# Blocks of a gated delta rule over memory on two DMA queues, and the substitution steps one place earlier: one core of a Trainium2

## The chip, the cores and the metric

The kernel runs on 1 core of one Trainium2 chip, as one launch. The metric is the device time in microseconds (us) of the whole launch; the engines named below are PE (TensorE), DVE (VectorE), ACT (ScalarE), POOL (GpSimd) and SP (SyncE, which here only issues DMAs). ACT computes, and its instruction stream can issue DMAs too.

## What is computed

One inference step of a small diffusion trunk with two layers on 128 context tokens and 512 latent tokens, model width 1024. Each layer is a half-step SwiGLU block, a token mixer, and another half-step SwiGLU block. The mixer of layer 0 runs retention (4 heads) beside a bidirectional gated delta rule (4 heads); the mixer of layer 1 is grouped-query attention. The part that matters here is the delta rule's triangular solve, for both scan directions (forward and backward):

```python
m = jnp.where(strict, jnp.einsum('bhncd,bhnsd->bhncs', kbc, kc) * decay, 0.0)
a_mat = m + jnp.eye(CHUNK)
sol = triangular_solve(a_mat, rhs, left_side=True, lower=True, unit_diagonal=True)
```

and the retention beside it, `scores = q k^T * decay; o = scores v + (q decayed) state`. All of it is float32.

## The kernel before

Every engine's instruction stream is written out by hand, in program order, and semaphores tie the streams together. An engine that waits holds everything behind it in its own stream. The SwiGLU blocks and the projections (the matmuls of line 330) come before and after the mixer; the change lies in the mixer of layer 0, some 80 us out of the launch.

The kernel takes the delta rule in 5 tiles of 128 tokens, 4 heads and 2 directions. `dve_prep` (L1426) writes the decayed key products into `gn`, 20 signals of `prep_out` in all. The triangular matrices of 128 x 128 are solved from their 32 x 32 diagonal blocks upwards. These diagonal blocks (20 matrices x 4 blocks, two directions) lie on different partitions, and the solve wants one block per partition: `sp_blocks_in` (L1443) writes them to a scratch tensor in memory, `scr_n`, with 8 DMAs (L1449, one for each direction d and block row b), waits until all 8 have landed, and reads them back into `blocks` with 8 more (L1453). Each moves 80 KB in runs of 32 elements (128 B), so 640 runs. The one semaphore `scr_in` counts 16 for each DMA: 128 after the outward ones, 256 when the blocks are in.

`dve_solve_steps` (L1460) then does forward substitution on all 80 partitions at once and both directions in one instruction: step k is a product (L1474) and a sum (L1478) of (31-k) x k elements in each direction, each one waiting for the one before it, k = 1 to 30.

DVE does these steps between the retention's own work. `dve_ret` runs over RET_UNITS = 10 units m (2 head pairs x 5 tiles). In each it multiplies two score matrices by the decay (`sc`, L1315), which PE waits for, and behind it come the steps from SOLVE_AT[m-2] up to, not including, SOLVE_AT[m-1], from m = 2 on. So unit 2 has steps 1 to 4, unit 3 steps 5 to 8, and so on, unit 9 steps 28 to 30.

ACT's stream at this place is `act_prep` (the exponentials), `act_values` (L1246), `act_ret_out` (the states `sro` at L1270 and, once PE has ended each head pair, L1274 and L1275), `act_k_turn`, `act_blocks_turn`. `act_values` copies 10 turned tiles u = 0 to 9 from 4 PSUM banks back to SBUF (L1250) as PE delivers them (`pe_values`, L1229); PE may turn tile u only when copy u-4 is done (`vt_out`). After tile 4 PE turns the retention keys (L1243), for which it waits for `prep_out` 20; DVE makes `kdt` (L1298) from them. `pe_ret` (L1324) starts when all 10 copies are done and `kdt` is ready: states (L1329), scores of units 0 and 1 (L1342), the state's part of the output (L1358), and then output matmuls (L1362) and scores in turn.

Of the kernel before, what the change touches and what calls it, by code (L numbers as in the profile page):

```python
# [84 lines left out]
def bass_hybrid_step(nc, ins, outs):  # L85
    with ExitStack() as ctx:
# [3 lines left out]
        def sem(name):  # L90
            return ctx.enter_context(nc.semaphore(name))

        def at(name, shape, offset, dt=F32):

            size = 2 if dt == BF16 else 4
            for n in shape[1:]:
                size *= n
            assert offset + size <= top, (name, offset + size)
            return nc.alloc_sbuf_tensor_at(name, shape, dt, offset=offset)
# [803 lines left out]
        def over_h(name, shape, offset, dt=F32):  # L903
# [9 lines left out]
        sc = [[at(f"sc{s}{m}", [P, NLAT], o_t + (2 * s + m) * 2048) for m in range(2)] for s in range(2)]  # L913
        kdt = at("kdt", [P, 2, 256], o_t + 8192)
        RET_UNITS = 2 * TT
        SOLVE_AT = (1, 5, 9, 13, 17, 21, 25, 28, 31)

        gn = at("gn", [P, 5 * GH, 2, 2, P], o_w + WB)
        blocks = at("blocks", [80, 2, 32, 32], o_w)
# [17 lines left out]
        prep_mm, e_ready, prep_out, scr_in, sub_mul, sub_add, yt_ready, nd_in, xa_zero, xd_in = (sem(n) for n in (  # L937
            "prep_mm", "e_ready", "prep_out", "scr_in", "sub_mul", "sub_add", "yt_ready", "nd_in", "xa_zero", "xd_in"))
# [5 lines left out]
        scr_n = nc.dram_tensor("scr_n", (2, P, 5 * GH * 32), F32, kind="Internal").ap()  # L944
# [299 lines left out]
                    mm.then_inc(kc_mm, 1)  # L1244

        def act_values(act):  # L1246
            for u in range(2 * TT):
                tile, b = (RV0, u) if u < TT else (GV0, u - TT)
                act.wait_ge(vt_mm, u + 1)
                nc.scalar.copy(proj[:, tile:tile + 4, b * P:(b + 1) * P],  # L1250
                               ps[:, 4 + u % 4, :].rearrange("p (h n) -> p h n", h=4)).then_inc(vt_out, 1)
# [25 lines left out]
        def score_bank(s, m):  # L1277

            return (1 + s, 5 * s)[m % 2]
# [9 lines left out]
        def dve_strip_diagonal(dve, h):  # L1289
            dve.wait_ge(strip_exp, h + 1)  # L1290
            nc.vector.tensor_tensor(strip[h][:, 384:512], strip[h][:, 384:512], ident[:, :], ALU.add).then_inc(strip_ready, 1)

        def dve_ret(dve):
            dve.wait_ge(krf_ready, 2)
            dve.wait_ge(kc_mm, 1)
            for d in range(2):
                for h in range(RH):
                    kd = nc.vector.tensor_scalar(kdt[:, d, h * RDK:(h + 1) * RDK], ps[:, 3, h * RDK:(h + 1) * RDK],  # L1298
                                                 kr_fac[:, 4 * d + h:4 * d + h + 1], None, ALU.mult)
            kd.then_inc(kdt_ready, 1)  # L1300
            for t in range(2):
                for d in range(2):
                    dve.wait_ge(qd_exp, 2 * t + d + 1)
                    nc.vector.tensor_tensor(qd[:, t, d, :], qd[:, t, d, :], proj[:, RQ0 + t, NCTX:T], ALU.mult).then_inc(qd_ready, 1)
            for m in range(RET_UNITS):
                p, i = m // TT, m % TT
                if i == 0:
                    dve.wait_ge(strip_ready, 2 * p + 2)
                for s in range(2):
                    dve.wait_ge(sc_mm, 2 * m + s + 1)  # L1310
                    if m >= 2:
                        dve.wait_ge(sc_used, 2 * (m - 2) + s + 1)
                    w = P if i == 0 else NLAT
                    o = 384 if i == 0 else 384 - P * (i - 1)
                    nc.vector.tensor_tensor(sc[s][m % 2][:, 0:w], ps[:, score_bank(s, m), 0:w], strip[2 * p + s][:, o:o + w],  # L1315
                                            ALU.mult).then_inc(sc_ready, 1)
                if m >= 2:
                    dve_solve_steps(dve, SOLVE_AT[m - 2], SOLVE_AT[m - 1])
                if i == TT - 1:
                    dve.wait_ge(sc_used, 2 * TT * (p + 1))  # L1320
                    nc.vector.tensor_copy(proj[:, RV0 + 2 * p, 0:NCTX], ps[:, 3, 0:NCTX])
                    nc.vector.tensor_copy(proj[:, RV0 + 2 * p, NCTX:T], ps[:, 4, :]).then_inc(o_out, 1)
# [103 lines left out]
        def dve_prep(dve):  # L1426
# [13 lines left out]
            for h in range(RH):  # L1440
                dve_strip_diagonal(dve, h)

        def sp_blocks_in(sp):  # L1443

            sp.wait_ge(prep_out, 20)
            for d in range(2):
                for b in range(4):
                    r = slice(32 * b, 32 * b + 32)
                    sp.dma_start(scr_n[d, r, :].rearrange("r (m c) -> r m c", c=32), gn[r, :, 0, d, r]).then_inc(scr_in, 16)  # L1449
            sp.wait_ge(scr_in, 128)  # L1450
            for d in range(2):
                for b in range(4):
                    sp.dma_start(blocks[20 * b:20 * b + 20, d, :, :],  # L1453
                                 scr_n[d, 32 * b:32 * b + 32, :].rearrange("r (m c) -> m r c", c=32)).then_inc(scr_in, 16)

        def two_slots(v, first, second, dims):

            return bass.AP(v.tensor, first, [[2048, 80], [second - first, 2]] + dims)

        def dve_solve_steps(dve, k0, k1):  # L1460
            b = blocks[:, :, :, :]
            if k0 == 1:
                dve.wait_ge(scr_in, 256)
            for k in range(k0, k1):
                rows, cols = 31 - k, k
                row = ((31 - k) * 32 + 32 - k, 1024 + k * 32)
                col = (31 - k, 1024 + (k + 1) * 32 + k)
                out = (32 - k, 1024 + (k + 1) * 32)
                if rows == 0:
                    continue  # L1470
                part = step[:, :, 0:rows * cols].rearrange("p s (i c) -> p s i c", c=cols)
                if k > 1:
                    dve.wait_ge(sub_add, k - 1)
                nc.vector.tensor_tensor(part, two_slots(b, *col, [[32, rows], [0, cols]]), two_slots(b, *row, [[0, rows], [1, cols]]),  # L1474
                                        ALU.mult).then_inc(sub_mul, 1)
                dve.wait_ge(sub_mul, k)
                o = two_slots(b, *out, [[32, rows], [1, cols]])
                nc.vector.tensor_tensor(o, o, part, ALU.add).then_inc(sub_add, 1)  # L1478
# [326 lines left out]
        def act_even(act):  # L1805
            act.wait_ge(ab_in, 16)
            nc.scalar.copy(ab_st[:, :, 0:16], ab_raw[:, :, :]).then_inc(ab_hi_ready, 1)
            act_even_in(act)
            act_prep(act)
            act_values(act)  # L1810
            act_ret_out(act)
            act_k_turn(act)
            act_blocks_turn(act)
            act_tnorm(act, "even_out")
            act_scan(act)
            act_linear(act, "even_out", 4)

        def dve_even(dve):
            dve.wait_ge(ab_hi_ready, 1)
            nc.vector.tensor_tensor(ab_sel[0:32, :], ident[0:32, 0:16], ident[0:32, 16:32], ALU.add)  # L1820
            nc.vector.tensor_tensor(ab_st[:, :, 16:32], ab_raw[:, :, :], ab_st[:, :, 0:16].bitcast(F32), ALU.subtract).then_inc(ab_lo_ready, 1)
            dve_even_in(dve)
            dve_gates_end(dve)
            dve_qk_scale(dve, 3)
            dve_prep(dve)
            dve_ret(dve)
            dve_solve_end(dve)
            dve_tnorm_rec(dve, "even_out")
            for j, t in enumerate(TNORMS["even_out"][0]):
                dve.wait_ge(tn_mm, 8 + j + 1)  # L1830
                dve.wait_ge(mo_gated, j + 1)
                nc.vector.scalar_tensor_tensor(proj[:, t, :], psf[:, tn_banks(j):tn_banks(j) + T], norm_cols[:, 0:1],
                                               proj[:, RG0 + j, :], ALU.mult, ALU.mult).then_inc(tn_out, 1)
            dve_scan(dve)
            dve_add_groups(dve, "even_out", 4, 1)
# [831 lines left out]
```

## Time and profile before

| | us |
|---|---|
| median of 3 runs | 2751.04 (2750.71 to 2752.88) |
| the profiled execution, whole | 2748.61 |
| its span, first to last instruction | 2746.8 |
| PE busy | 2639.1 (96%) |
| DVE busy | 1617.6 (59%) |
| ACT busy | 889.8 (32%) |
| POOL busy | 297.6 (11%) |

All rows of the profile are of that one execution. Times in them are from the start of its span. The "chain that ended last" follows the work back from the last instruction, at each step to what released it; only what lies on it sets the time. A DMA's row on SP's queue shows the time for which the issuing stream was held, not the transfer.

### The profile page before, as it was taken

The page shows a single profiled execution, that of the slowest core. Times are in us where ns is not written, and L with a number is a line of the kernel's source. Part 1 is how long each engine was busy: PE and PEld are TensorE (multiplying, and loading weights), DVE is VectorE, ACT ScalarE, POOL GpSimd, SP SyncE. Part 2 cuts the span into 40 slices and gives each one's busy share as a digit, 9 for nine tenths or more (in the row PEclk, how much of TensorE's full clock was granted, in tenths as well). Part 3 has the DMA queues.
Part 4 walks back from the last instruction along what each step waited for, and adds up shares of the span by engine and source line. Part 5 has one row for each costly group of instructions (what it writes and reads, how often), then busy time and mean ns, then how long its engine had stood idle before and what let it go on. Part 6 is the DMA issues. An engine that isn't in the chain of part 4 may idle for free.

```text
span 2746.8 us, 47491 instructions
## 1 busy us (share of the span) xinstructions
PE 2639.1 (96%) x18581; PEld 2543.8 (93%) x18581; DVE 1617.6 (59%) x2533; ACT 889.8 (32%) x1448; POOL 297.6 (11%) x258
## 2 busy tenths in 40 slices
PE   5999999999988799999999999999989999999998
PEld 3999999999957799999999999999967799999998
DVE  3797777635583677878766543524667754323325
ACT  3312112524334452211236222124446643221123
POOL 1000000300001320000012000002145530000002
PEclk8999999999998899999999999999989999999999
DMA  7455454421113144644543332323210042222223
GB/s 242 131 156 144 152 153 124 138 77 62 41 24 83 63 138 138 178 137 146 151 137 93 125 89 95 104 76 117 92 58 1 2 123 69 85 76 77 76 71 106
DMA packets 352255, 285.17 MB, mean 104 GB/s; under 512 B 29628, under 2 KB 312376, under 8 KB 352120
## 3 DMA queue, kind: packets, MB, share of 16 engines
q1 hardware_dynamic: 352120, 283.33, 34.1%
q8 instruction: 90, 1.47, 0.2%
q14 instruction: 45, 0.37, 0.0%
HBM read 276.35 MB, written 5.64 MB: 103 GB/s over the span
## 4 chain that ended last, share of the span: by engine, by line
PE 87%; DVE 6%; issue 3%; ACT 1%; POOL 0%; SPq 0%; DVEq 0%; DMA 0%; POOLq 0%; ACTq 0%
PE ps L330 78%; PE ps L2226 1%; PE ps L2239 1%; PE ps L2216 1%; DVE mod_acc L390 1%; PE ps L2217 1%; DVE step L1474 1%; DVE w_lo L311 1%; DVE x L692 0%; DVE a_neg L2324 0%; DVE blocks L1478 0%; DVE pt L2337 0%; PE ps L844 0%; DVE mod_t L402 0%; PE ps L1995 0%
## 5 line engine op out<-in xcount | busy, mean ns | idle before, releaser
L330 PE MATMUL ps<-h_hi,w_hi 128*128 128x320 f32 x3712 | 1154.3, 311 | 5.4 <-DVE h_lo L561 3.7
L330 PE MATMUL ps<-h_hi,w_lo 128*128 128x320 f32 x3712 | 1147.9, 309 | 0.0
L330 PE MATMUL ps<-h_lo,w_hi 128*128 128x320 f32 x3712 | 1147.9, 309 | 0.0
L330 PEld LDWEIGHTS ps<-h_hi,w_hi 128*128 128x128 f32 x3712 | 697.9, 188 | 13.0 <-issue 11.8
L330 PEld LDWEIGHTS ps<-h_lo,w_hi 128*128 128x128 f32 x3712 | 697.9, 188 | 1.0 <-issue 0.5
L330 PEld LDWEIGHTS ps<-h_hi,w_lo 128*128 128x128 f32 x3712 | 697.7, 188 | 0.0
L302 ACT CAST w_hi<-w_raw 128x1024 fp32r<-128x1024 f32 x376 | 374.5, 1045 | 589.5 <-PE ps L330 571.9
L311 DVE TENSOR_TENSOR w_lo<-w_raw,w_hi 128x1024 fp32r<-128x1024 f32 x376 | 453.6, 1248 | 11.3 <-ACT w_hi L302 5.9
L330 PE MATMUL ps<-hid_hi,w_hi 128*128 128x320 f32 x1408 | 437.0, 310 | 0.0
L330 PE MATMUL ps<-hid_hi,w_lo 128*128 128x320 f32 x1408 | 435.1, 309 | 0.0
L330 PE MATMUL ps<-hid_lo,w_hi 128*128 128x320 f32 x1408 | 435.1, 309 | 0.0
L720 DVE TENSOR_TENSOR tmp_b<-tmp_a,ps 128x640 f32<-128x640 f32 x88 | 72.2, 821 | 544.7 <-ACT tmp_a L660 544.7
L660 ACT ACTIVATE tmp_a<-ps 128x640 f32<-128x640 f32 x88 | 62.0, 704 | 828.5 <-PE ps L330 828.4
L390 DVE SCALAR_TENSOR_TENSOR mod_acc<-mod_raw,cond,mod_acc 128x512 f32<-128x512 f32 x448 | 302.1, 745 | 0.0
L330 PEld LDWEIGHTS ps<-hid_hi,w_hi 128*128 128x128 f32 x1408 | 264.4, 188 | 0.3
L330 PEld LDWEIGHTS ps<-hid_lo,w_hi 128*128 128x128 f32 x1408 | 264.4, 188 | 0.3
L330 PEld LDWEIGHTS ps<-hid_hi,w_lo 128*128 128x128 f32 x1408 | 264.3, 188 | 0.0
L692 DVE SCALAR_TENSOR_TENSOR x<-ps,gate,x 128x128 f32 (+2 forms) x336 | 124.1, 432 | 212.3 <-PE ps L330 212.0
L490 POOL TENSOR_TENSOR sq_acc<-sq 128x320 f32<-128x320 f32 x14 | 20.6, 1469 | 1768.8 <-ACT sq L482 1734.4
L494 POOL TENSOR_TENSOR sq_acc<-sq_acc,sq 128x320 f32<-128x320 f32 x84 | 104.3, 1242 | 132.3 <-ACT sq L482 129.0
L541 ACT ACTIVATE h_raw<-h_raw,mods,ada_scale 128x128 f32<-128x128 f32 (+2 forms) x144 | 74.2, 558 | 26.7 <-DVE h_raw L534 14.4
L2324 DVE TENSOR_REDUCE a_neg<-ps 128x1 f32<-128x640 f32 (+1 forms) x80 | 57.1, 715 | 37.5 <-PE ps L2217 37.4
(274 smaller groups left out, 2051.8 us busy)
## 6 DMA issues: line engine op xcount, KB each, us to landing
w_raw<-in_ffn_w_in_dram SPq DMA_DIRECT2D x176, 512.0 KB, 5.2
mod_raw<-in_mod_w_dram SPq DMA_DIRECT2D x64, 1024.0 KB, 5.2
w_raw<-in_ffn_w_out_dram SPq DMA_DIRECT2D x96, 512.0 KB, 4.4
w_raw<-in_even_w_in_dram SPq DMA_DIRECT2D x28, 512.0 KB, 4.5
w_raw<-in_ffn_w_out_dram SPq DMA_DIRECT2D x32, 384.0 KB, 5.4
mod_first<-in_mod_w_dram SPq DMA_DIRECT2D x4, 2048.0 KB, 18.9
w_raw<-in_even_w_out_dram SPq DMA_DIRECT2D x16, 512.0 KB, 4.3
w_raw<-in_odd_w_out_dram SPq DMA_DIRECT2D x16, 512.0 KB, 4.0
```

Of the source, the lines that this page charges most:

```text
L302: nc.scalar.copy(w_hi[s][:, k, :], w_raw[s][:, k, :]).then_inc(whi_ready, 1)
L311: nc.vector.tensor_tensor(w_lo[s][:, k, :], w_raw[s][:, k, :], w_hi[s][:, k, :].bitcast(F32), ALU.subtract).then_inc(wlo_ready, 1)
L330: mm = nc.tensor.matmul(ps[:, 4 * s + 2 * n + b, 0:HALF], w[s][:, k, cols], v[:, k, b * HALF:(b + 1) * HALF], start=(first and k == 0), st ...
L390: nc.vector.scalar_tensor_tensor(mod_acc[:, s, :], mod_raw[k][:, j, :], cond[:, s, kt:kt + 1], mod_acc[:, s, :], ALU.mult, ALU.add).then_i ...
L494: nc.gpsimd.tensor_tensor(sq_acc[:, :], sq_acc[:, :], sq[:, n, :], ALU.add).then_inc(sq_sum, 1)
L541: ins_ = nc.scalar.activation(h_raw[:, t, c0:c1], h_raw[:, t, c0:c1], ACT.Identity, bias=mods[:, layer * MT + 3 * j * DT + t, st:st + 1], ...
L660: nc.scalar.activation(tmp_a[s][:, :].rearrange("p (b n) -> p b n", b=2), ps[:, 4 * s:4 * s + 2, 0:HALF], ACT.Silu).then_inc(silu_done, 1)
L692: last = nc.vector.scalar_tensor_tensor(v, ps[:, 4 * s + 2 * n + b:4 * s + 2 * n + b + 1, c0:c1], gate[:, ds(tile + n, 1), st:st + 1], v, ...
L720: nc.vector.tensor_tensor(tmp_b[s][:, :].rearrange("p (b n) -> p b n", b=2), tmp_a[s][:, :].rearrange("p (b n) -> p b n", b=2), ps[:, 4 * ...
L1474: nc.vector.tensor_tensor(part, two_slots(b, *col, [[32, rows], [0, cols]]), two_slots(b, *row, [[0, rows], [1, cols]]), ALU.mult).then_in ...
L2216: nc.tensor.matmul(psf[:, c:c + k1 - k0], q_st[:, h, :], keys_a[:, h // 4, k0:k1], start=True, stop=False)
L2324: nc.vector.reduce_max(a_neg[:, u % AH:u % AH + 1], score_cols(u), AX.X if u < AH else AX.XY, negate=True).then_inc(at_neg, 1)
```

## The change

The 16 DMAs are split by scan direction. SP's queue keeps those of d = 0; those of d = 1 are issued in ACT's stream: the four outward ones ahead of the first copy of `act_values`, once `prep_out` is 20, and the four inward ones ahead of copy 5, once all eight outward ones have landed (`scr_in` 128). DVE's substitution steps begin one unit earlier, in unit 1, where unit 2 was the first, and they are dealt out anew: unit 1 steps 1 to 5, unit 2 steps 6 to 8, unit 3 steps 9 to 12, unit 4 steps 13 to 16, units 5 to 8 three each (17 to 28), unit 9 steps 29 and 30. The number of steps, their order and their data stay.

```diff
-        SOLVE_AT = (1, 5, 9, 13, 17, 21, 25, 28, 31)
+        SOLVE_AT = (1, 6, 9, 13, 17, 20, 23, 26, 29, 31)
@@ act_values
+            act.wait_ge(prep_out, 20)
+            blocks_out(nc.scalar, 1)
             for u in range(2 * TT):
+                if u == 5:
+                    act.wait_ge(scr_in, 128)
+                    blocks_in(nc.scalar, 1)
@@ dve_ret
-                if m >= 2:
-                    dve_solve_steps(dve, SOLVE_AT[m - 2], SOLVE_AT[m - 1])
+                if m >= 1:
+                    dve_solve_steps(dve, SOLVE_AT[m - 1], SOLVE_AT[m])
@@ new, ahead of sp_blocks_in
+        def blocks_out(engine, d):
+            for b in range(4):
+                r = slice(32 * b, 32 * b + 32)
+                engine.dma_start(scr_n[d, r, :].rearrange("r (m c) -> r m c", c=32), gn[r, :, 0, d, r]).then_inc(scr_in, 16)
+        def blocks_in(engine, d):
+            for b in range(4):
+                engine.dma_start(blocks[20 * b:20 * b + 20, d, :, :],
+                                 scr_n[d, 32 * b:32 * b + 32, :].rearrange("r (m c) -> m r c", c=32)).then_inc(scr_in, 16)
@@ sp_blocks_in
             sp.wait_ge(prep_out, 20)
-            for d in range(2):
-                for b in range(4):
...
+            blocks_out(sp, 0)
             sp.wait_ge(scr_in, 128)
-            for d in range(2):
-                for b in range(4):
...
+            blocks_in(sp, 0)
```

## Rows read from the trace of the kernel before

**Rows 1.** The page: busy time of the engines, and the chain that ended last.
```profile
span 2746.8 us, 47491 instructions
PE 2639.1 (96%) x18581; PEld 2543.8 (93%) x18581; DVE 1617.6 (59%) x2533; ACT 889.8 (32%) x1448; POOL 297.6 (11%) x258
PE 87%; DVE 6%; issue 3%; ACT 1%; POOL 0%; SPq 0%; DVEq 0%; DMA 0%; POOLq 0%; ACTq 0%
```
**Rows 2.** Chain that ended last, 776 to 792 us: start, us, what.
```profile
777.01 0.61 DVE gn L1436
777.64 0.63 SPq L1449
778.31 0.64 SPq L1449
...
782.39 2.26 DMA scr_n<-gn
784.67 0.32 SPq L1453
785.03 0.47 SPq L1453
...
787.41 0.79 SPq L1453
788.24 0.56 SPq L1453
788.84 2.54 DMA blocks<-scr_n
791.41 0.27 DVE step L1474
```
**Rows 3.** DVE timeline, 780 to 832 us: start, us, line, tiles, [idle before <- releaser].
```profile
786.20 1.29 DVE L1315 TENSOR_TENSOR sc<-ps,strip 128x512 f32<-128x512 f32 x2 [0.30 <-PE ps L1342]
789.81 1.29 DVE L1315 TENSOR_TENSOR sc<-ps,strip 128x512 f32<-128x512 f32 x2 [2.32 <-PE ps L1342]
791.41 0.26 DVE L1474 TENSOR_TENSOR step<-blocks 80x60 f32<-80x60 f32 x1 [0.31 <-DMA blocks<-scr_n]
...
795.26 0.42 DVE L1474 TENSOR_TENSOR step<-blocks 80x260 f32<-80x260 f32 x1
...
828.01 1.28 DVE L1315 TENSOR_TENSOR sc<-ps,strip 128x512 f32<-128x512 f32 x2
829.21 0.32 DVE L1474 TENSOR_TENSOR step<-blocks 80x168 f32<-80x168 f32 x1
...
829.92 0.28 DVE L1474 TENSOR_TENSOR step<-blocks 80x116 f32<-80x116 f32 x1
```
**Rows 4.** Chain that ended last, 828 to 832 us.
```profile
828.01 0.69 DVE sc L1315
828.75 2.00 PE ps L1362 x4
830.77 0.27 ACT proj L1274
```
**Rows 5.** ACT timeline, 777 to 804 us, columns as in Rows 3.
```profile
777.56 0.59 ACT L1250 COPY proj<-ps 128x512 f32<-128x512 f32 x1 [1.27 <-PE ps L1238]
779.27 4.31 ACT L1250 COPY proj<-ps 128x512 f32<-128x512 f32 x8 [0.27 <-PE ps L1238]
784.85 1.19 ACT L1270 COPY sro<-ps 64x512 f32<-64x512 f32 x2 [1.27 <-PE ps L1329]
803.73 0.27 ACT L1274 COPY proj<-ps 128x128 f32<-128x128 f32 x1 [17.70 <-PE ps L1362]
```
**Rows 6.** PE timeline, 776 to 790 us, columns as in Rows 3.
```profile
776.44 3.90 PE L1238 MATMUL ps<-ident,proj 128*128 128x128 f32 x20 [2.89 <-ACT e_dec L1418]
783.72 1.09 PE L1329 MATMUL ps<-proj,kdt 128*64 128x128 f32 x16 [0.98 <-ACT proj L1250]
784.84 1.35 PE L1342 MATMUL ps<-proj 64*128 64x128 f32 x8
```
**Rows 7.** Issue on SP's queue, ns min/median/max; tiles scr_n and blocks.
```profile
L1449 SPq DMA_DIRECT2D scr_n<-gn x8: 627/637/639, 777.6 to 782.4; - x8
L1453 SPq DMA_DIRECT2D blocks<-scr_n x8: 323/557/787, 784.7 to 788.8; - x8
```
**Rows 8.** Windows: us, busy (x instructions) by engine, granted PE clock, DMA share, GB/s.
```profile
777.64:784.67 7.03, 6.05 (x54) 5.74 (x52) 4.78 (x16) 5.30 (x10) 0.00 (x0) 0.86 0.55 93
778.50:779.00 0.50, 0.50 (x4) 0.50 (x3) 0.00 (x0) 0.50 (x1) 0.00 (x0) 0.50 0.09 16
779.00:779.50 0.50, 0.50 (x5) 0.50 (x4) 0.00 (x0) 0.23 (x1) 0.00 (x0) 0.50 0.89 148
785.50:786.00 0.50, 0.50 (x4) 0.00 (x0) 0.40 (x2) 0.50 (x1) 0.00 (x0) 1.00 0.41 66
788.50:789.00 0.50, 0.50 (x4) 0.33 (x5) 0.00 (x0) 0.00 (x0) 0.00 (x0) 1.00 0.86 135
```
**Rows 9.** Windows with PE's clock in two stretches that follow each other, columns as in Rows 8.
```profile
772.90:776.30 3.40, 0.65 (x6) 0.46 (x5) 2.54 (x4) 2.40 (x7) 0.00 (x0) 0.98 0.00 0
776.30:779.70 3.40, 3.26 (x16) 3.29 (x17) 2.09 (x6) 1.61 (x3) 0.00 (x0) 0.52 0.16 27
```

More of the change, by code:

```diff
@@ L1441, in dve_prep @@
                 dve_strip_diagonal(dve, h)
+        def blocks_out(engine, d):
[6 more added lines that the diff above has]
+                                 scr_n[d, 32 * b:32 * b + 32, :].rearrange("r (m c) -> m r c", c=32)).then_inc(scr_in, 16)
         def sp_blocks_in(sp):
             sp.wait_ge(prep_out, 20)
-            for d in range(2):
-                for b in range(4):
-                    r = slice(32 * b, 32 * b + 32)
-                    sp.dma_start(scr_n[d, r, :].rearrange("r (m c) -> r m c", c=32), gn[r, :, 0, d, r]).then_inc(scr_in, 16)
+            blocks_out(sp, 0)
             sp.wait_ge(scr_in, 128)
-            for d in range(2):
-                for b in range(4):
-                    sp.dma_start(blocks[20 * b:20 * b + 20, d, :, :],
-                                 scr_n[d, 32 * b:32 * b + 32, :].rearrange("r (m c) -> m r c", c=32)).then_inc(scr_in, 16)
+            blocks_in(sp, 0)
         def two_slots(v, first, second, dims):
```

## The prediction, made before the changed kernel was built or run

> **What bounds the kernel now.** I read the page first: PE is busy 96% of the span and holds 87% of the chain that ended last, the whole DMA share of that chain is below half a per cent [rows 1]. So a change in the mixer can only give back what the chain spends there, and the next view is the chain itself around the DMAs. There the reader sees: DVE finishes `gn`, SP issues eight outward DMAs of some 0.68 us each from 777.64 on, 2.26 us later the last has landed, SP issues eight inward ones from 784.67 on, 2.54 us behind the last issue the blocks are in, and DVE's first step starts at 791.41 [rows 2].
>
> That looks like 13.8 us of DMA on the critical path. The DVE timeline says otherwise. DVE has the scores of units 0 to 2 to do in the same time, and what it loses is its idle time between the end of unit 1's scores (786.20 + 1.29 = 787.49) and the first step: 2.32 us, in which it waits for PE's scores of unit 2, and 0.31 us, in which it waits for the blocks, 2.63 us together [rows 3]. From 791.41 to the scores of unit 9 at 828.01 DVE is full: what stands there is scores and steps only, and PE and ACT wait for it. After that the chain goes from the scores of unit 9 over PE's last output matmuls to ACT at 830.77 [rows 4], so what DVE does behind those scores (steps 28 to 30) costs nothing. What sets the end of this stage is therefore one sum: the moment at which DVE has finished unit 1's scores, plus idle time, plus DVE's work up to the scores of unit 9. What follows the stage is released by it in turn, and I count each us here as one us of the launch.
>
> The start of that sum is set by ACT and PE, not by the DMAs. PE's `pe_ret` starts at 783.72, released by ACT's last copy [rows 6], which ends at 779.27 + 4.31 = 783.58 [rows 5]. From 783.72 over the states and the scores of units 0 and 1 to DVE's 787.49 it is 3.77 us of work with no slack [rows 3, 6]. The copies of `act_values` are thus on the path today.
>
> **The steps moved up one place.** They take the place of the idle 2.63 us: with the blocks there in time, DVE goes from unit 1's scores into steps 1 to 5 without a pause. These take from 791.41 to 794.06 for the first four and some 0.9 us for the fifth [rows 3], 3.6 us; in that time PE does what made DVE wait 2.32 us, so unit 2's scores are there. Gain: 2.63 us. The new deal of the steps also takes something back. Before, 27 steps lay ahead of unit 9's scores, now 28 do. Step 28 costs 829.92 - 829.21 = 0.71 us [rows 3] and moves from a place that is hidden onto the path. Net: -2.63 + 0.71 = -1.92 us, if nothing else moved. No other new wait in PE's stream appears: with three steps per unit DVE still spends some 4 us between two pairs of scores, while PE needs 2.00 us for the output matmuls [rows 4] and, with half as much in them, less for the scores.
>
> **SP's part.** It loses four issues in each direction, each 0.68 us from start to start outward [rows 2]. By issue alone the outward blocks would all have landed 4 x 0.68 = 2.7 us earlier, at 781.9. But the two queues feed the same DMA engines: outward, these were busy 0.55 of 7.03 us, that is 3.87 us of all sixteen, and the first packets ran at about 778.95 [rows 8]. 778.95 + 3.87 = 782.8, and some 0.3 us until the semaphore is seen: I take 783.2, as the share does not quite reach 1 (0.89 at its best there). Inward the engines ran at a share of 0.86 and 135 GB/s [rows 8], so 157 GB/s if they were full, and 8 x 80 KB (0.655 MB) take at least 4.2 us, against 4.2 us in which the issues came; from 783.2, with 0.9 us until the first packets and 0.3 us for the end, the blocks are in at 788.6, against 791.41. That is 2.8 us earlier, and not what decides, as the next part shows.
>
> **ACT's part, the price.** ACT's stream gets eight DMAs and two waits, and behind them stand the ten copies that PE waits for. The trace has no DMA issued by ACT. The nearest rows are SP's, with the same shape: 0.68 us outward from start to start, and inward 0.32 to 0.79 us held, 0.36 to 0.83 from start to start [rows 2, 7]. The bounds for an issue on ACT are nothing (a stream that only drops it into a queue) and 1.4 us (twice SP's, below); I take SP's. Step by step:
> - The four outward issues start when `gn` is done, at 777.64, and hold ACT until 777.64 + 4 x 0.68 = 780.4. Before, the first copy started at 777.56 [rows 5]. PE goes on turning tiles 0 to 3 and then waits.
> - Copies 0 to 4 are then ready and run at the pace of the eight in rows 5, (4.31 - 0.59) / 7 = 0.53 us: the fifth starts at 782.5. PE's key turning comes some 1.3 us later than it did, which delays `kdt` and `qd` on DVE, but they stay ahead of what follows.
> - The wait for all eight outward DMAs ends at 783.2. It costs even with free issues: copy 5 can't start before.
> - Four inward issues. At SP's mean they are 4 x 0.59 = 2.4 us, at its slowest 4 x 0.83 = 3.3 us. With two queues on engines that were already at a share of 0.86, the slower half is the likelier; I take 0.70 each, 2.8 us, so until 786.0.
> - Copies 5 to 9: 4 x 0.53 + 0.59 = 2.7 us, until 788.75.
>
> So the last copy ends at 788.75, not at 783.58: 5.2 us later, and PE and DVE's unit 1 move with it, to 787.49 + 5.2 = 792.7. The blocks (788.6) have long been there. From there to unit 9's scores: 828.01 - 787.49 - 2.63 + 0.71 = 38.6 us, so these start at 831.3, against 828.01: **+3.3 us**. The same as one line: +5.2 for ACT, -1.92 for the steps.
>
> **PE's clock.** PE would stand nearly idle from about 783.6 to 788.8, with one tile to turn. Rows show what such a stretch does: from 772.90 PE was busy 0.65 us of 3.40, and in the 3.40 us after that its granted clock was 0.52, the 1.2 GHz level, against 0.98 before [rows 9]. A fall here would meet the states (1.09 us) and the first scores (1.35 us) [rows 6], which could take twice that. The low stretch could lie before them as well as on them. Bounds: 0 and +2.4 us (both doubled); I take +0.5. Forecast: 3.3 + 0.5 = **+3.8 us**.
>
> **The rivals.**
 Outward: eight issues in turn until 783.0, landed 784.7 as before; copies 0 to 4 until 785.2; then ACT's four inward ones between SP's last three, 7 x 0.65 = 4.6 us, until 789.7; copies 5 to 9 until 792.5. That is 8.9 us later than 783.58, less 1.92: +7.0 us, and with the clock +7.5 us. This is the case on the slower side; the total passes 5.5 us, slower than can be told from no change, from an issue on ACT of about 1.1 us on (outward and inward alike). For it: eight outward issues of 627 to 639 ns with no spread look like a generator that works run by run, 640 runs in 0.64 us [rows 7], and the trace doesn't show whether there are two. Against it: nothing in the trace, where only one stream issues.
> - B: ACT's issues are nearly free. Then only the wait for the outward blocks counts: copies 5 to 9 from 783.2 to 785.9, 2.3 us later, less 1.92: +0.4 us.
> - C: ACT is not in the way at all (the outward blocks land before copy 5 would start, near 781.2). Then the steps' gain stands alone, -1.9 us. Against it: the DMA work of 3.87 us does not fit in by then [rows 8].
> - D: the blocks come later than unit 1's scores, since both queues stand in front of full engines. Step 1 would wait for them, and each us of it is on the path. It would take a landing after 792.7, 4 us beyond my sum, so it stands beside A only.
>
> The Trainium skill has a rule that speaks against this change and is rival A: Perfetto Trace Analysis, section "DMA Instruction — HWDGE (DVE, Sync)", says that the block which generates descriptors is shared by two sequencers and locked for exclusive use while one generates. By that rule the time is +7.5 us, by the forecast +3.8 us; no row of before can tell, since its one DMA stream never meets a second. The skill's page DMA: Bandwidth & Descriptors, section "Issuing engines are not separate DMA queues", adds that issuing from several engines saves the sequencer's time only; the share of 0.86 with one queue [rows 8] fits that.
>
> **How the numbers follow.** The profiled execution took 2748.61 us around a span of 2746.8, and the median of three is 2751.04, 2.4 us more; a delay of this kind adds to both alike. The prediction is against the median: 2751.0 + 3.8 = 2754.8 us. A would give 2758.5, B 2751.4, C 2749.1. Chances: forecast 0.60, A (with D) 0.19, B 0.15, C 0.05, anything else 0.01. The range of 8 in 10 takes the forecast with its bounds (inward issues of 0.59 and 0.83, clock 0 and +2.4: from 3.3 - 0.4 = +2.9 to 3.3 + 0.5 + 2.4 = +6.2), most of A and the upper part of B: 2750.5 to 2759.3. A measurement of this kernel can tell about 0.2% from no change, that is 5.5 us. The forecast, B and C lie within it; most of A and the upper edge of the forecast do not: slower 0.20, same 0.78, faster 0.02, as no case worked out here gains over 2 us of the 5.5.
>
> **What would show it right or wrong** in the changed kernel's profile: on ACT's queue four outward issues of 0.64 us side by side with SP's (rival A: both streams some 1.3 us per issue; B: well below 0.3); the last copy of L1250 near 788.8, `pe_ret` right behind it; DVE going from unit 1's scores into L1474 with no idle time before it (C: at 787.5; D: an idle time that ends by the DMA); unit 9's scores at 831 to 832; PE's granted clock near 0.5 somewhere from 786 to 790. The prediction would be wrong if DVE had idle time again inside the steps, if the stage after it took up the delay, or if a second DMA queue cost time elsewhere in the launch.

## The result

The changed kernel takes 2754.52 us (median of 22 runs, 2753.31 to 2759.37), the kernel before in the same comparison 2750.89 us (22 runs). The ratio is 1.0015 (95% interval 1.0008 to 1.0021): 3.6 us slower, inside the 0.2% that the prediction set as the limit of what can be told, though the many runs resolve it. Forecast were 2754.8 us.

The page after, in the parts that answer to [rows 1]: the second DMA queue appears as q10, the chain's shares are what they were.

```profile
span 2752.2 us, 47491 instructions
PE 2641.8 (96%) x18581; PEld 2545.7 (92%) x18581; DVE 1615.4 (59%) x2533; ACT 889.5 (32%) x1448; POOL 298.2 (11%) x258
q1 hardware_dynamic: 346896, 282.67, 33.9%
q10 hardware_dynamic: 5224, 0.66, 0.2%
PE 87%; DVE 6%; issue 3%; ACT 1%; POOL 0%; DVEq 0%; ACTq 0%; DMA 0%; POOLq 0%; SPq 0%
```

Times of two traces can't be laid beside each other as they stand: the launch is 1.3 us ahead when it reaches the stage. So all that follows is counted from the end of the last gn product (L1436 before, L1441 after), at 777.61 before and at 776.30 after. This is the chain of the changed kernel, which answers to [rows 2]:

```profile
776.33 0.69 ACTq L1452
777.05 0.87 ACTq L1452
...
778.65 3.32 DMA scr_n<-gn
781.99 0.32 SPq L1457
...
783.01 0.87 ACTq L1457
783.91 1.23 ACTq L1457
785.18 2.55 ACT proj L1255 x5
787.86 1.97 PE ps L1334 x16
789.84 2.43 PE ps L1347 x8
792.26 1.27 DVE sc L1320 x2
793.53 0.17 DVE step L1485
```

Before, the chain stayed with SP's DMAs until DVE's first step. Now it leaves them and goes through ACT: its four outward issues, the wait until all eight have landed, its four inward issues, five copies, and then PE. ACT's timeline has the same as [rows 5]; the idle time ahead of the second set of copies is the inward issues:

```profile
776.33 3.00 ACTq L1452 DMA_DIRECT2D scr_n<-gn  x4
779.37 2.55 ACT L1255 COPY proj<-ps 128x512 f32<-128x512 f32 x5 [4.39 <-PE ps L1238]
781.99 3.15 ACTq L1457 DMA_DIRECT2D blocks<-scr_n  x4
785.18 2.54 ACT L1255 COPY proj<-ps 128x512 f32<-128x512 f32 x5 [3.25 <-DMA blocks<-scr_n]
789.87 1.19 ACT L1275 COPY sro<-ps 64x512 f32<-64x512 f32 x2 [2.15 <-PE ps L1334]
```

DVE, against [rows 3]: unit 1's scores, then the first step with no idle time, and at the end unit 9's scores; behind them, against [rows 4], PE and ACT.

```profile
792.24 1.29 DVE L1320 TENSOR_TENSOR sc<-ps,strip 128x512 f32<-128x512 f32 x2 [1.09 <-PE ps L1347]
793.45 0.24 DVE L1485 TENSOR_TENSOR step<-blocks 80x60 f32<-80x60 f32 x1
...
831.80 1.28 DVE L1320 TENSOR_TENSOR sc<-ps,strip 128x512 f32<-128x512 f32 x2
```
```profile
831.80 0.69 DVE sc L1320
...
832.54 2.00 PE ps L1367 x4
...
834.56 0.27 ACT proj L1279
```

The stage, from the last gn product to ACT's copy after the second head pair, is thus 834.56 - 776.30 = 58.26 us long, against 830.77 - 777.61 = 53.16: +5.10 us in these two executions. The spans differ by 5.4: -1.3 ahead of the stage, +5.1 in it, +1.6 behind it. The last part can't be put down to the change: in the ten profiled executions of this document the launch takes 776.0 to 779.3 us up to the last gn product and 1916.0 to 1918.1 us behind the stage, in no order that follows the edits, and before's is the shortest of the latter (v_early, the second fastest kernel, has 1918.0). Half of the 1.6 us is the spreading matmuls of L871, 6.94 us long here and 6.07 before, at a granted clock that is low for longer. The medians (+3.6; by the interval of the ratio +2.2 to +5.8) are the fairer measure of the whole; the stage is read from the traces, one execution each, and bears a us or two of PE's clock.

### The profile page after: what moved, and what is told of

Same layout as the page of the kernel before. It is cut to its first block, busy times and chain, and to the rows that moved or that the text cites. A ratio compares the mean times of both kernels' runs of the same rounds, so it can differ in the third digit from the quotient of the medians.

```text
span 2752.2 us, 47491 instructions
## 1 busy us (share of the span) xinstructions
PE 2641.8 (96%) x18581; PEld 2545.7 (92%) x18581; DVE 1615.4 (59%) x2533; ACT 889.5 (32%) x1448; POOL 298.2 (11%) x258
## 4 chain that ended last, share of the span: by engine, by line
PE 87%; DVE 6%; issue 3%; ACT 1%; POOL 0%; DVEq 0%; ACTq 0%; DMA 0%; POOLq 0%; SPq 0%
PE ps L330 78%; PE ps L2250 1%; PE ps L2237 1%; PE ps L2227 1%; DVE mod_acc L390 1%; PE ps L2228 1%; DVE step L1485 1%; DVE w_lo L311 1%; DVE x L692 0%; DVE a_neg L2335 0%; DVE blocks L1489 0%; DVE sc L1320 0%; DVE pt L2348 0%; PE ps L844 0%; DVE mod_t L402 0%
## 5 line engine op out<-in xcount | busy, mean ns | idle before, releaser
L330 PEld LDWEIGHTS ps<-h_hi,w_hi 128*128 128x128 f32 x3712 | 698.1, 188 | 13.0 <-issue 11.8
```

Source lines behind the costliest of these rows:

```text
L330: mm = nc.tensor.matmul(ps[:, 4 * s + 2 * n + b, 0:HALF], w[s][:, k, cols], v[:, k, b * HALF:(b + 1) * HALF], start=(first and k == 0), st ...
```

## The experiments

All times in us. "Stage" is as above, from one profiled execution; "last copy" and "unit 1" are the ends of ACT's last copy in `act_values` and of DVE's scores of unit 1, "step 1" the start of the first step, all counted from the last gn product. The whole is the median of 11 runs (22 for the change) and its difference from the median of before in the same comparison (2751.3, for the change 2750.9). An interval is some 0.09% to either side for those of 11 runs, that is 2.5 us, so differences under that are read in the trace.

| kernel | last copy | unit 1 | step 1 | stage | whole | difference |
|---|---|---|---|---|---|---|
| before | 5.97 | 9.88 | 13.80 | 53.16 | | |
| the change | 11.42 | 17.23 | 17.15 | 58.26 | 2754.5 | +3.6 |
| x_steps | 4.48 | 8.35 | 13.71 | 54.87 | 2751.6 | +0.3 |
| x_split | 11.36 | 17.24 | 20.73 | 60.07 | 2757.6 | +6.3 |
| x_outact | 9.13 | 12.97 | 12.89 | 54.03 | 2750.7 | -0.6 |
| x_warm | 14.43 | 19.00 | 18.92 | 60.05 | 2756.8 | +5.5 |
| x_warm2 | 11.76 | 15.60 | 15.51 | 56.66 | 2752.4 | +1.1 |
| x_wait | 9.60 | 15.48 | 15.40 | 56.54 | 2754.1 | +2.8 |
| v_early | 6.04 | 9.97 | 9.88 | 51.02 | 2748.5 | -2.8 |
| v_early2 | 4.49 | 8.35 | 8.98 | 50.14 | 2747.8 | -3.5 |

(A value for step 1 just under that for unit 1 is the overlap of two instructions that follow each other without a pause.)

Two things are to be read from the columns before the single runs. First, stage minus step 1: it is 41.11 to 41.16 us in the eight kernels with the steps' new places and 39.34 and 39.36 us in the two with the old ones (where unit 2's scores lie ahead of step 1, and step 28 behind the end of the sum). So for a given deal of the steps, the start of step 1 sets the end of the stage to 0.05 us, whoever issues the DMAs. Second, the stage's difference from before is larger than the whole's in all nine kernels, by 0.5 to 2.4 us. All nine are taken against the one profiled execution of before, whose whole (2748.6) lies 2.3 us under the median of 22 runs (2750.9); a stage that was short in that execution would explain an offset of this kind, but one profile can't show it. Kernels with the same placing of the steps are best compared with each other.

PE's granted clock is the other thing that differs between executions: `act_values` and `pe_values` are the same in before, x_steps, v_early and v_early2 up to the last copy, and it ends at 5.97, 4.48, 6.04 and 4.49. In the first and third of them PE turned its first tiles at the 1.2 GHz level (3.90 and 3.99 us for 20 rows of the trace), in the other two at the high one (2.37 us).

The theory is the prediction's: one sum on DVE, whose start is set by ACT's copies; DMA issues and a wait put ahead of those copies are paid in full, and the steps' new places give back the idle time that they fill. The main rival is that the DMAs themselves are the bound, or that the two queues stand in each other's way.

**The steps' new places alone (x_steps).**

```diff
--- before
-        SOLVE_AT = (1, 5, 9, 13, 17, 21, 25, 28, 31)
+        SOLVE_AT = (1, 6, 9, 13, 17, 20, 23, 26, 29, 31)
-                if m >= 2:
-                    dve_solve_steps(dve, SOLVE_AT[m - 2], SOLVE_AT[m - 1])
+                if m >= 1:
+                    dve_solve_steps(dve, SOLVE_AT[m - 1], SOLVE_AT[m])
```

> The steps' new places alone: all 16 DMAs stay on SP's queue, as before. My theory (one sum on DVE: end of unit 1's scores, idle time, work up to unit 9's scores): the blocks land at their old place, 13.8 us after the last gn, 3.9 us after unit 1's scores; DVE now waits for them with unit 2's scores behind the steps. 3.9 us idle in place of 2.6 us, and step 28 moved ahead of unit 9's scores (0.7 us): +2.0 us against before. A rival that takes the 16 DMAs' 13.8 us off the path whatever the order is expects no change from this edit alone (0 us), and one in which moving steps up always fills idle time expects -1.9 us.

```profile
790.22 0.25 DVE L1474 TENSOR_TENSOR step<-blocks 80x60 f32<-80x60 f32 x1 [5.36 <-DMA blocks<-scr_n]
```

The stage grew by 1.7 us, as the theory has it and neither of its rivals: the steps stand at the head of DVE's stream, and it waits 5.36 us for the blocks with unit 2's scores ready behind them. (It was to wait 3.9 us; the copies were 1.5 us earlier in this execution, by the clock, and with the blocks as the bound, that only made the wait longer.) The whole (+0.3, interval 0.9991 to 1.0009) can't confirm that much and doesn't exclude it. The steps pay only with the blocks there by the end of unit 1.

**The two queues alone (x_split).**

```diff
--- after
-        SOLVE_AT = (1, 6, 9, 13, 17, 20, 23, 26, 29, 31)
+        SOLVE_AT = (1, 5, 9, 13, 17, 21, 25, 28, 31)
-                if m >= 1:
-                    dve_solve_steps(dve, SOLVE_AT[m - 1], SOLVE_AT[m])
+                if m >= 2:
+                    dve_solve_steps(dve, SOLVE_AT[m - 2], SOLVE_AT[m - 1])
```

> The two queues alone: ACT issues the DMAs of the backward direction as in the change, the steps stay where they were before. My theory: the last copy of act_values is 5.4 us later, and PE's low clock meets the states and first scores for 1.9 us more, so unit 1's scores end 7.3 us later; only the 0.31 us in which DVE waited for the blocks is saved. +7.0 us, +5.1 us where the clock does not fall. Rival (the DMAs were the bound, and halving the issues helps): the blocks are 1.4 us earlier or more, so -0.3 to -1.4 us.

Stage +6.9, whole +6.3 (1.0014 to 1.0032). The rival, for which the DMAs were the bound, falls. The last copy and unit 1 are where the change has them (11.36 and 17.24), so that delay comes with the second queue (ACT's issues, its waits, and the low clock behind them), not with the steps, and with them in place the steps' new places are worth 60.07 - 58.26 = 1.8 us.

**Only the outward DMAs on ACT (x_outact).**

```diff
--- after, act_values
-                if u == 5:
-                    act.wait_ge(scr_in, 128)
-                    blocks_in(nc.scalar, 1)
--- after, sp_blocks_in
             blocks_in(sp, 0)
+            blocks_in(sp, 1)
```

> ACT issues only the four outward DMAs of the backward direction and doesn't wait for any; all eight inward ones are on SP's queue; steps as in the change. My theory: the outward blocks land 5.7 us after the last gn, as in the change; ACT's last copy ends at 3.1 + 5.3 = 8.4 us after gn in place of 11.4, 2.5 us later than before; the inward issues take 4.7 us and land 2.5 us later, 12.9 us after gn; unit 1's scores end at 9.9 + 2.5 = 12.4 us after gn, so DVE idles 0.5 us. Sum: 2.5 - 1.9 + 0.5 = +1.1 us against before, 2.5 us or more faster than the change. A rival that puts the change's loss on the DMA engines (packets of two queues in each other's way) expects no gain here against the change: +3.6 us.

Stage 4.2 us shorter than the change's, +0.9 against before; whole 2750.7. The outward issues on ACT alone cost the last copy 3.2 us (9.13 against 5.97), more than the 2.5 expected, since PE turned tiles 5 to 9 at a low clock here (3.87 us for the five tiles, 20 rows in the trace, where the same takes 2.35 at the high one in before):

```profile
783.85 3.87 PE L1238 MATMUL ps<-ident,proj 128*128 128x128 f32 x20
```

Behind them the states and scores ran at the high clock (1.09 and 1.35 us), so of the 4.2 us against the change 2.3 are the earlier last copy and some 1.9 the clock. Packets of two queues outward were in this kernel too, and it lost nothing by them: outward, that rival falls. Inward, only SP's queue was used here.

**The wait alone (x_wait).** Steps as in the change, all 16 DMAs on SP, and in ACT's stream only the wait.

```diff
--- after, act_values
-            act.wait_ge(prep_out, 20)
-            blocks_out(nc.scalar, 1)
             for u in range(2 * TT):
                 if u == 5:
                     act.wait_ge(scr_in, 128)
-                    blocks_in(nc.scalar, 1)
--- after, sp_blocks_in
             blocks_out(sp, 0)
+            blocks_out(sp, 1)
             sp.wait_ge(scr_in, 128)
             blocks_in(sp, 0)
+            blocks_in(sp, 1)
```

> The wait alone: SP issues all 16 DMAs as before, ACT issues none but waits ahead of copy 5 until the outward blocks have landed; steps as in the change. My theory: the outward blocks land 7.0 us after the last gn, copies 5 to 9 end at 9.7 us, unit 1's scores at 13.6 us, and the blocks are in at 13.7 us, so that the wait is hidden behind the DMAs: the same stage as with the steps' new places alone, +1.7 us against before in the profile, up to 1.9 us more where PE's clock falls. Rival (the wait is the main price of the change, not ACT's issues): close to the change, +3.6 us or more.

```profile
784.77 2.54 ACT L1252 COPY proj<-ps 128x512 f32<-128x512 f32 x5 [5.02 <-DMA scr_n<-gn]
```

The last copy ends at 9.60, as worked out; but then PE's clock is low for the states and the scores, unit 1 ends at 15.48 in place of 13.6, past the blocks. Stage +3.4, whole +2.8 (1.0004 to 1.0022): the upper end of what was expected. With no DMA on ACT at all, a wait for landed blocks ahead of copies that PE needs comes near the change. It is a longer wait than the change's (until 7.0 us after the last gn product, where two queues land the blocks at 5.7), so its price is not the share that the wait has in the change. That the wait would be hidden behind the DMAs would have held only at the high clock.

**The clock (x_warm and x_warm2).** Unused matmuls on PE in the stretch where it stands idle.

```diff
--- after, pe_values (x_warm: 24 and 7; x_warm2: 12 and 3)
+                if u == 9:
+                    for _ in range(12):
+                        nc.tensor.matmul(ps[:, 0, 0:P], ident[:, :], ident[:, :], start=True, stop=True)
                 if u >= 4:
                     pe.wait_ge(vt_out, u - 3)
...
+            for _ in range(3):
+                nc.tensor.matmul(ps[:, 0, 0:P], ident[:, :], ident[:, :], start=True, stop=True)
```

> The change, with 24 matmuls of 128 x 128 on PE ahead of the turn of tile 9 and 7 behind it, whose results are not used: they fill the stretch in which PE stands idle while ACT issues and waits (3.1 us and 0.9 us). My theory: of the 7.35 us by which unit 1's scores end later in the change, 1.9 us come from the low clock that follows the idle stretch (states 1.97 us for 1.09, scores 2.44 us for 1.35); with PE kept busy the clock stays at its high level there, and the time is 1.9 us below the change, +1.7 us against before. Rival (the low clock lies where nothing waits, or comes from elsewhere): as the change, +3.6 us; with the extra matmuls in the way, some tenths more.

This one missed: whole +5.5, stage 60.05. The clock did stay high, but I had mis-sized the fill; its matmuls ran 5.52 us and held up tile 9. So the same with half:

> The change with fewer unused matmuls on PE: 12 ahead of the turn of tile 9 and 3 behind it. In x_warm each took 0.23 us, not the 0.11 us that I had reckoned (one row's count is two passes per matmul), so its 24 ran 5.5 us and stood in the way of tile 9 by 3 us. 12 take 2.8 us, inside the 3.1 us that PE stands idle there, and 3 take 0.7 us of the next 0.9. My theory: the states take 1.1 us again and the scores 1.35 us (1.97 and 2.44 in the change), unit 1's scores end 15.3 us after the last gn (17.2 in the change), and the time is up to 1.9 us below the change. Rival (the low clock lies where nothing waits): the same stage time as the change.

Two windows of the change (ahead of the states, and the states and scores themselves), then the same of x_warm2; columns as in [rows 8]:

```profile
782.60:785.80 3.20, 0.04 (x1) 0.00 (x0) 2.43 (x5) 0.62 (x2) 0.00 (x0) 0.90 0.69 108
787.86:792.20 4.34, 4.34 (x26) 3.00 (x28) 0.49 (x2) 1.16 (x2) 0.00 (x0) 0.52 0.05 9
```
```profile
785.10:789.10 4.00, 3.95 (x36) 3.76 (x34) 1.18 (x2) 2.64 (x5) 0.00 (x0) 1.00 0.84 133
789.15:791.50 2.35, 2.35 (x24) 1.38 (x24) 0.49 (x2) 1.16 (x2) 0.00 (x0) 1.00 0.00 0
```

PE busy 0.04 us of 3.20, and then states and scores at a granted clock of 0.52, the 1.2 GHz level, 4.34 us long; PE busy throughout, and they run at 1.00 in 2.35 us. Although the last copy is even 0.3 us later in x_warm2, unit 1 ends 1.6 us earlier and the stage is 1.6 us shorter. What the low clock costs on the states and scores is thus measured: 4.34 - 2.35 = 2.0 us of the change's stage. That the fill is what kept it away is likely, but not isolated. The two executions differ already before the fill: in the change PE turned tiles 0 to 3 at the low level, and in x_warm and x_warm2 the low level came at tiles 5 to 8 (3.30 and 3.33 us, where the change took 1.91) and was over when the fill began:

```profile
776.08 1.94 PE L1241 MATMUL ps<-ident,proj 128*128 128x128 f32 x16 [2.88 <-ACT e_dec L1428]
781.94 3.33 PE L1241 MATMUL ps<-ident,proj 128*128 128x128 f32 x16
785.10 2.84 PE L1237 MATMUL ps<-ident 128*128 128x128 f32 x24
```

x_outact, without any fill but also without the idle stretch ahead of tile 9, has its low stretch at tiles 5 to 9 and runs the states at 1.00. By the medians x_warm2 is 2.1 us below the change, but the intervals of the two (1.0008 to 1.0021 and 0.9998 to 1.0016) overlap. More profiles of one kernel would be needed to settle it.

**A version without the price (v_early, v_early2).** What the steps need is blocks that are there by the end of unit 1, with nothing in ACT's stream. SP has no work from 747 us on until the last gn product, so it can write the blocks out as each tile of `gn` is made.

```diff
--- after, sp_blocks_in
-            sp.wait_ge(prep_out, 20)
-            blocks_out(sp, 0)
-            sp.wait_ge(scr_in, 128)
-            blocks_in(sp, 0)
+            for i, n in enumerate(PREP_TILES):
+                for d in range(2):
+                    v, m = 2 * i + d, GH * q_of(d, n)
+                    sp.wait_ge(prep_out, 2 * v + 1)
+                    for b in range(4):
+                        r = slice(32 * b, 32 * b + 32)
+                        sp.dma_start(scr_n[d, r, 32 * m:32 * (m + GH)].rearrange("r (m c) -> r m c", c=32),
+                                     gn[r, m:m + GH, 0, d, r]).then_inc(scr_in, 16)
+            sp.wait_ge(scr_in, 640)
+            blocks_in(sp, 0)
+            blocks_in(sp, 1)
--- after, act_values: all of its DMAs and waits on them are gone
--- after, dve_solve_steps (and sp's later wait from 320 to 832)
-                dve.wait_ge(scr_in, 256)
+                dve.wait_ge(scr_in, 768)
```

v_early2 gives two of the eight inward DMAs to ACT, behind its last copy:

```diff
--- v_early, act_values, behind the loop of copies
+            act.wait_ge(scr_in, 640)
+            blocks_in(nc.scalar, 1, (2, 3))
--- v_early, sp_blocks_in
-            blocks_in(sp, 1)
+            blocks_in(sp, 1, (0, 1))
```

> All DMAs on SP's queue and none in ACT's stream, but the outward ones go out tile by tile as gn is made: 40 DMAs of 16 KB, the last four as soon as the last tile's products are there; steps as in the change. SP is idle then. My theory: the outward blocks have landed some 2.9 us after the last gn (7.0 before), the eight inward issues take 4.7 us and land 2.5 us later, at 10.2 us; ACT's copies are where they were before, unit 1's scores end at 9.9 us: DVE idles 0.3 us in place of 2.6, step 28 costs 0.7: -1.6 us against before. Rival (DMA traffic beside the gn products slows DVE or PE, or issues of small DMAs don't get cheaper): no gain, 0 to +2 us.

> As v_early, but two of the eight inward DMAs are issued by ACT, behind its last copy, where it waits 1.3 us for PE anyway. My theory: the blocks are in at about 9.4 us after the last gn, ahead of unit 1's scores (9.9 us), nothing else moves: -1.9 us against before. Rival: the two issues hold ACT longer than the 1.3 us, its copies of the states come later, and PE waits for them: as v_early or up to 1 us above it.

SP's queue and DVE in v_early:

```profile
750.48 26.72 SPq L1463 DMA_DIRECT2D scr_n<-gn  x40
778.32 4.63 SPq L1452 DMA_DIRECT2D blocks<-scr_n  x8
```
```profile
784.72 1.29 DVE L1315 TENSOR_TENSOR sc<-ps,strip 128x512 f32<-128x512 f32 x2 [0.30 <-PE ps L1342]
785.92 0.24 DVE L1487 TENSOR_TENSOR step<-blocks 80x60 f32<-80x60 f32 x1
```

The outward blocks had landed 778.32 - 776.04 = 2.3 us after the last gn product (7.0 before), unit 1 ends where it did (9.97), and the first step follows it at once. Stage -2.1, whole 2748.5 us: 2.8 us below before, ratio 0.9990 (0.9981 to 0.9999), and 6.0 us below the change. v_early2, with two inward DMAs behind ACT's last copy, gives 2747.8 us with the same ratio and interval. Its first step started 0.9 us earlier in the profile, but the copies were 1.5 us earlier there by the clock, and DVE waited 0.63 us for the blocks, so the two can't be ranked. Both beat the kernel before by a tenth of a per cent.

## Why the prediction was right, step by step

- **The bound.** DVE's sum from the end of unit 1 to unit 9's scores, with its start set by ACT's copies: right. x_split and x_outact move the last copy, and the stage follows; x_steps moves only the steps, and the stage follows the blocks; and from the start of step 1 on, the eight kernels with the new places take the same 41.1 us.
- **The steps' gain, -1.92 us.** From the end of unit 1 to the start of unit 9's scores it took 831.80 - 793.53 = 38.27 us, against 40.52 before: -2.25. x_split against the change gives 1.8 as well. Right, also in that nothing in PE's stream became a wait of its own.
- **SP's part.** Outward blocks landed 5.7 us after the last gn product, where 783.2 - 777.64 = 5.6 was reckoned. Right. Inward, DMA traffic ends some 11.8 us after the last gn product, where 11.0 was reckoned: the 157 GB/s that I took as the engines' limit are not reached (below). It cost nothing, since unit 1 ended 5 us later.
- **ACT's price, +5.2 us.** Measured 11.42 - 5.97 = 5.45. The outward issues held ACT 3.00 us (2.7 reckoned), the inward ones 3.15 (2.8), the last two of these 0.87 and 1.23 us each. In the change the 5.45 fall into two parts. Up to copy 5 it is 2.3 us: ACT is free for it at 5.62, behind its four outward issues and five copies, and the wait for the outward blocks ends at 5.69, so the two are tied, and either alone would cost nearly the same; five copies from 5.69 on would end at 8.2 in place of 5.97. The four inward issues are the other 3.2. The prices of the single edits, 3.6 in x_wait and 3.2 in x_outact, are not parts of this sum: in x_wait one queue issues all eight and the wait lasts until 7.0 us, and in x_outact PE's low clock is in it.
- **PE's clock, +0.5 us.** The mechanism was right and the size, inside the bounds of 0 and 2.4, too small: unit 1 ended 7.35 us later, 1.9 us more than the copies explain. I had taken a fifth of the upper bound because the low stretch might have lain ahead of the states; in the change, in x_split and in x_wait it lay on them in full (1.97 or 1.98 us for 1.09); in x_outact it lay ahead of them, on tiles 5 to 9.
- **The sum, +3.8 us.** The medians give +3.6, the two profiled stages +5.1. That the total is so near the medians is partly luck. The stage's sum by the trace is 5.45 + 1.9 - 2.25 = 5.1, and what lies above the forecast is mostly the clock term. The interval of the whole, +2.2 to +5.8, holds both values. Whether the median is lower because the clock falls elsewhere in other executions of the change, or because before's profiled stage was a short one, one profile per kernel can't show. That stays open.
- **Rival A, issues that take turns,** fell by the trace, with both streams issuing at once:

```profile
L1452 SPq DMA_DIRECT2D scr_n<-gn x4: 628/646/655, 776.3 to 778.4; - x4
L1452 ACTq DMA_DIRECT2D scr_n<-gn x4: 669/685/867, 776.3 to 778.6; - x4
L1457 SPq DMA_DIRECT2D blocks<-scr_n x4: 323/544/1224, 782.0 to 783.5; - x4
L1457 ACTq DMA_DIRECT2D blocks<-scr_n x4: 289/762/1226, 782.0 to 783.9; - x4
```

  Both queues' four outward issues run from 776.3 on side by side, at 646 and 685 ns against 637 for one stream alone [rows 7]. One generator locked for exclusive use, as the Trainium skill's page Perfetto Trace Analysis has it (section "DMA Instruction — HWDGE (DVE, Sync)"), would show some 1.3 us for each; the measurement decides against it for this pair of streams. Inward the last issues do take 1.2 us. Full DMA engines are the likelier reason, since the DMA share stands at 0.86 and the rate near 134 GB/s meanwhile, and since all eight issues are done in 3.15 us where one stream alone needed 4.73; no run was made to tell the two apart there. One side sum of rival A was off as well: by the prediction's own steps the total passes 5.5 us from some 0.93 us for each issue on ACT, not 1.1. Nothing measured hangs on it, as the issues took 0.75 and 0.79 us on the mean.
- **Rival B** (issues on ACT nearly free) falls by the 3.00 and 3.15 us; **C** (ACT not in the way) and **D** (blocks later than unit 1) by DVE's rows above.

## What to carry to other kernels

A DMA issue is an instruction of the stream that makes it: before issues are moved from a queue that only issues to an engine that computes, look who waits for the next instructions of that engine, and count each issue (0.7 to 0.8 us here for 640 runs) and the wait that comes with them. A wait costs nothing more where the issues ahead of it last as long, as here. A faster transfer is worth only the idle time that its consumer really has, here 2.6 us of the 13.8 that the DMAs took; and that was had more cheaply by starting the transfers as their source was made, on the stream that had nothing else to do. An idle stretch opened on PE can be paid a second time by its clock: in all three kernels in which PE stood idle for 3 us or more ahead of tile 9 (the change, x_split, x_wait), the states and scores behind it ran at the 1.2 GHz level, some 2 us longer.

## What the runs showed of the hardware that I had not expected

- One and the same pattern, read back from memory as 20 x 32 runs of 128 B by 8 DMAs, moves at 134 to 135 GB/s with one queue and with two. Outward the second queue helps. With one queue the eight DMAs took 7.0 us from the first issue to the last landing, 93 GB/s on the mean [rows 8], and the issues set the pace; with two queues they took 5.7 us, 115 GB/s on the mean. Without the head and the tail, that is 125 GB/s (779.00 to 784.00 before) against 188 (777.50 to 780.50 in the change). The DMA share stood above 1 there, so packets of the two queues were in flight on an engine at the same time:

```profile
778.50:779.00 0.50, 0.14 (x2) 0.00 (x0) 0.00 (x0) 0.00 (x0) 0.00 (x0) 1.00 1.36 213
787.00:787.50 0.50, 0.00 (x0) 0.00 (x0) 0.00 (x0) 0.50 (x2) 0.00 (x0) 0.50 0.86 135
```

So the second queue made the stretch outward some 1.5 times as fast and brought nothing inward, where the rate stays at 135 GB/s for this pattern at a share of 0.86. What sets it was not tried.
- An issue of 128 runs in place of 640 took 0.43 us at the median in v_early, against 0.64: cutting the DMAs into fifths makes the issues 3.4 times as dear in sum (40 x 0.43 against 8 x 0.64), which is free only because SP had nothing else to do.
